# Encoder layer with state-space and neighbourhood-attention heads: seven stretches of work rewritten as four blocks

## The chip, the cores and the metric

One Trainium2 chip, all 8 cores, each with its own share of the work and no exchange between them. The metric is device time in microseconds of the slowest core.

## The reference

One layer over x of 4 x 8192 x 1024. Core c takes batch c // 2 and half s = c % 2; for s = 0 the sequence is turned round, so that each core owns the last 4096 tokens of what it is given and sees the other 4096 as context.

```python
hn = rms_norm(h, norm_pre)
u_s, z_s, q, k, v, z_n = split(hn @ w_in)          # 6 x 512 columns
y_s = s5_bidirectional(u_s, ...)                   # 32 groups x 16 channels, 64 complex states
y_s = gelu(y_s); y_s = y_s * sigmoid(y_s @ w_glu + b_glu) * silu(z_s)
y_n = neighborhood_attention_2d(q, k, v, rpb) * silu(z_n)   # 8 heads, window 8 x 16 on rows of 64
h = h + rms_norm(concat([y_s, y_n]) @ w_out, norm_post)
h = h + sigmoid(h @ w_ple_gate) * rms_norm(p @ w_ple, ple_norm)
```

The state-space part (SSM) scans the whole sequence forwards and backwards; only the owned half of its output is wanted. z_s, q and z_n are wanted for the owned half, k and v for it and a rim of it.

## The kernel before, in words

Seven functions run one after the other. Most end with the block barrier of all engines, and within each the order of every engine is written out by hand; semaphores join them. PSUM banks are handed out by `Banks.take`, which counts fills and reads of each bank.

- `phase_a` (lines 145 to 323): 64 tiles of 128 tokens. ScalarE squares and scales a tile (L223, L225) with POOL's reciprocal root by POW between (L209, L211); TensorE transposes it (L248); VectorE multiplies with npre (L289); TensorE projects to u, and to z_s for the owned half (L262). u is transposed once more (L274) into U, group by group (L316).
- `phase_params` (326 to 515): powers of the diagonal, the B and C matrices and the lag-0 matrices T8, nearly all on VectorE (helpers at L397, L401, L406; RECIPROCAL L449; the mask L499).
- `phase_r1` (518 to 613): for 64 group-directions, matrices of eight lags (L590) and the chunk states (L606), evicted at L566 and L556.
- `phase_scan` (616 to 668): 128 steps in order, each of five to eight small TENSOR_TENSOR on VectorE (L631, L647), with ScalarE filing the history.
- `phase_r2` (671 to 801): for 32 groups, C of seven lags and both directions (L753), Toeplitz matrices (L768), outputs (L780 to L789).
- `phase_s` (804 to 931): GELU and half-GLU, 32 tiles of 128 tokens: transposes (L856, L865), matmul (L874, bias row L875), gate (L923).
- `phase_n` (944 to 1500): one loop of i over query tiles of 128 (two grid rows), with the work of other tiles between the eight heads: scores against four or five key tiles (L1250), Exp (L1137, L1143), product with the bias table's exponential (L1372), weighted values with a column of 2.0 beside each head's 64 value columns (L1265, 65 columns out), a RECIPROCAL of four denominators for a quad of heads (L1385) and the gate (L1386, L1391); transposes of x, mix, p and h1 (L1229); projections (L1340, L1355); output (L1314), its PLE input (L1323), the gate (L1302) and the norms (L1455 to L1466). Weights come by a casting DMA of POOL's queue (L1061, L1066), tiles by SP's queue.

The eviction of the denominators, in the kernel's words:

```python
e.settle(q.reciprocal(out=rd, in_=pv[:, :, 64]))
e.settle(q.tensor_tensor(out=wt[quad][:], in0=zn[...], in1=rd.unsqueeze(2).broadcast_to([128, 4, 64]), op=ALU.mult))
```

## Time and profile before

| what | value |
|---|---|
| median of 3 runs | 2593.72 us (2592.48 to 2594.52) |
| profiled execution, span of the slowest core (3) | 2615.7 us |
| spans of the 8 cores | 2577.3 to 2615.7 us |
| busy: PE / DVE / ACT / POOL | 1522.2 / 1443.5 / 1009.8 / 186.8 us |
| HBM read, written | 115.30 MB, 25.17 MB |

PE is TensorE's matmuls, PEld its weight loads, DVE VectorE, ACT ScalarE, POOL GpSimd, SP the sync engine, whose queue issues DMAs. A share of busy time is a mean over stretches with different limits, so each stretch must be read by itself. For the profiled execution the span is given and no time around it; it is 0.8% above the median of the runs.

### The profile page before, as it was taken

The page shows a single profiled execution, that of the slowest core. Times are in us where ns is not written, and L with a number is a line of the kernel's source. Part 1 is how long each engine was busy: PE and PEld are TensorE (multiplying, and loading weights), DVE is VectorE, ACT ScalarE, POOL GpSimd, SP SyncE. Part 2 cuts the span into 40 slices and gives each one's busy share as a digit, 9 for nine tenths or more (in the row PEclk, how much of TensorE's full clock was granted, in tenths as well). Part 3 has the DMA queues.
Part 4 walks back from the last instruction along what each step waited for, and adds up shares of the span by engine and source line. Part 5 has one row for each costly group of instructions (what it writes and reads, how often), then busy time and mean ns, then how long its engine had stood idle before and what let it go on. Part 6 is the DMA issues. An engine that isn't in the chain of part 4 may idle for free. (4 is left out here: it accounts for less than half of the span.)

```text
span 2615.7 us, 35623 instructions; the slowest of 8 cores (2577.3 to 2615.7 us)
## 1 busy us (share of the span) xinstructions
PE 1522.2 (58%) x11040; PEld 868.0 (33%) x11040; DVE 1443.5 (55%) x2645; ACT 1009.8 (39%) x1939; POOL 186.8 (7%) x435
## 2 busy tenths in 40 slices
PE   3899900004810004655656328888888888898735
PEld 2444400003710003444522114444444444444422
DVE  3665469788976665555523214454545545554533
ACT  5654210102511333333332125465655546564534
POOL 2211000000000000000000220010101001000010
PEclk9777755556965557777755559778787887878767
DMA  6433010000000000000021392111112111111150
GB/s 169 148 119 129 33 38 0 17 0 1 3 1 1 0 10 8 1 1 1 1 57 42 88 169 87 47 59 58 71 51 76 57 57 60 57 50 41 53 79 24
DMA packets 59365, 128.29 MB, mean 49 GB/s; under 512 B 20400, under 2 KB 37296, under 8 KB 53808
## 3 DMA queue, kind: packets, MB, share of 16 engines
q1 hardware_dynamic: 29968, 93.75, 10.8%
q0 software_dynamic: 29216, 32.28, 6.3%
q8 instruction: 95, 1.56, 0.2%
q14 instruction: 86, 0.70, 0.1%
HBM read 115.30 MB, written 25.17 MB: 54 GB/s over the span
## 5 line engine op out<-in xcount | busy, mean ns | idle before, releaser
L753 PE MATMUL ps<-sb_CfS,sb_MMb 128*128 128x128 bf16 x448 | 47.4, 264 | 382.6 <-DVE sb_MMb L737 341.8
L1250 PE MATMUL ps<-sb_QT,sb_KT 64*128 64x128 bf16 x1264 | 166.6, 264 | 149.9 <-ACT sb_PT L1143 96.0
L262 PE MATMUL ps<-sb_wu,sb_hnT 128*128 128x512 bf16 x768 | 214.5, 441 | 0.0
L1372 DVE TENSOR_TENSOR sb_PT<-sb_PT,sb_tab 128x640 bf16<-128x640 bf16 (+1 forms) x256 | 121.9, 484 | 142.0 <-ACT sb_PT L1143 96.0
L1137 ACT ACTIVATE sb_PT<-ps 128x512 bf16<-128x512 f32 x256 | 151.9, 594 | 111.2 <-PE ps L1250 111.2
L1250 PEld LDWEIGHTS ps<-sb_QT,sb_KT 64*128 64x128 bf16 x1264 | 94.8, 112 | 231.6 <-issue 224.2
L753 PEld LDWEIGHTS ps<-sb_CfS,sb_MMb 128*128 128x128 bf16 x448 | 34.9, 117 | 389.4 <-issue 389.4
L1302 PE MATMUL ps<-sb_wgate,sb_h1T 128*128 128x512 bf16 x512 | 160.3, 483 | 1.2 <-DVE sb_h1T L1411 1.2
L389 PE MATMUL ps<-sb_CpS,sb_BnS 128*128 128x128 bf16 x64 | 7.1, 311 | 260.4 <-DVEq L490 260.4
L1355 PE MATMUL ps<-sb_hnTg,sb_wq 128*128 128x512 bf16 (+1 forms) x544 | 119.7, 380 | 21.0 <-DVE sb_V L1476 21.0
L1340 PE MATMUL ps<-sb_wq,sb_hnTg 128*128 128x512 bf16 x528 | 124.5, 390 | 0.0
L1314 PE MATMUL ps<-sb_wout,sb_mixT 128*128 128x512 bf16 x512 | 118.5, 386 | 0.0
L1441 DVE SCALAR_TENSOR_TENSOR sb_et<-sb_sg,sb_et 128x1024 f32<-128x1024 bf16 x32 | 39.2, 1225 | 142.6 <-ACT sb_sg L1177 142.6
L262 PEld LDWEIGHTS ps<-sb_wu,sb_hnT 128*128 128x128 bf16 x768 | 82.1, 110 | 102.8 <-issue 99.9
L289 DVE TENSOR_TENSOR sb_hnT<-ps,sb_npre 128x1024 bf16<-128x1024 bf16 x64 | 78.1, 1220 | 47.3 <-PE ps L248 47.2
L1265 PE MATMUL ps<-sb_V,sb_PT 128*128 128x65 bf16 x1264 | 103.0, 225 | 1.1 <-DVE sb_PT L1372 0.6
L225 ACT ACTIVATE sb_xs<-sb_xin,sb_rs 128x1024 bf16<-128x1024 f32 x64 | 73.5, 1148 | 73.9 <-POOL sb_rs L211 73.9
L697 DVE CAST sb_C<-ps 128x384 bf16<-128x384 f32 x64 | 35.7, 558 | 109.3 <-PE ps L753 109.3
L695 ACT ACTIVATE sb_C<-ps 128x512 bf16<-128x512 f32 x64 | 43.1, 673 | 136.7 <-PE ps L753 136.7
L389 PEld LDWEIGHTS ps<-sb_CpS,sb_BnS 128*128 128x128 bf16 x64 | 6.7, 146 | 260.9 <-issue 260.9
L1302 PEld LDWEIGHTS ps<-sb_wgate,sb_h1T 128*128 128x128 bf16 x512 | 60.3, 123 | 87.2 <-issue 60.0
L874 PE MATMUL ps<-sb_wglu,sb_ygT 128*128 128x512 bf16 x128 | 59.7, 620 | 49.6 <-DVE sb_ygT L914 47.3
(200 smaller groups left out, 3557.9 us busy)
## 6 DMA issues: line engine op xcount, KB each, us to landing
sb_xin<-x_all SPq DMA_DIRECT2D x32, 1024.0 KB, 5.6
sb_xinN<-x_all SPq DMA_DIRECT2D x34, 512.0 KB, 4.9
sb_xr<-x_all SPq DMA_DIRECT2D x32, 512.0 KB, 3.4
out<-sb_et POOLq DMA_DIRECT2D x32, 512.0 KB, 3.0
zs_d<-sb_zst SPq DMA_DIRECT2D x4, 1024.0 KB, 4.0
sb_zsl<-zs_d SPq DMA_DIRECT2D x4, 1024.0 KB, 5.6
mix_d<-sb_mixs SPq DMA_DIRECT2D x4, 1024.0 KB, 4.8
sb_wq<-w_in POOLq DMA_DIRECT2D x32, 128.0 KB, 16.2
```

The source lines that it names most:

```text
L225: q.activation(out=xs[s % 2][:], in_=xt, func=AF.Copy, scale=rs[:, s:s + 1]).then_inc(s_xs, 1)
L262: ins = q.matmul(B.f32(k), lhsT=hnT[hb][:, kt, j, :], rhs=wu[:, kt, c0:c0 + 512], start=(kt == 0), stop=(kt == 7))
L289: B.emptied(k, q.tensor_tensor(out=hnT[(s // 8) % 2][:, :, s % 8, :], in0=pT, in1=npre[:].unsqueeze(2).broadcast_to([128, 8, 128]), op=ALU ...
L753: ins = q.matmul(B.f32(k)[:, xx * 128:(xx + 1) * 128], lhsT=MMb[d][:, a + xx, :], rhs=CfS[:, d * 32 + t, :], start=True, stop=True)
L1137: ins = q.activation(out=PT[h % 4][:, 0:n4, :], in_=B.f32(k)[:, 0:n4 * 128].rearrange("p (a b) -> p a b", a=n4), func=AF.Exp)
L1250: ins = q.matmul(B.f32(k)[:, (n % 4) * 128:(n % 4 + 1) * 128], lhsT=KT[lo:lo + 64, hp, sg3 * 512 + pt * 128:sg3 * 512 + (pt + 1) * 128], r ...
L1265: ins = q.matmul(B.f32(k)[:, (hh % 4) * 65:(hh % 4) * 65 + 65], lhsT=PT[hh % 4][:, n, :], rhs=V[:, sg3 * 4 + pt, hh, :], start=(n == 0), s ...
L1302: ins = q.matmul(B.f32(k), lhsT=h1T[:, kt, :], rhs=wgate[:, kt, half * 512:(half + 1) * 512], start=(kt == 0), stop=(kt == 7))
L1314: ins = q.matmul(B.f32(k), lhsT=mixT[:, kt, :], rhs=wout[:, kt, half * 512:(half + 1) * 512], start=(kt == 0), stop=(kt == 7))
L1340: ins = q.matmul(B.f32(k), lhsT=hT[:, kt, cols], rhs=wq[:, kt, w0:w0 + 512], start=(kt == 0), stop=(kt == 7))
L1355: ins = q.matmul(B.f32(k)[:, 0:512 - x0], lhsT=wq[:, kt, w0 + ct * 128:w0 + (ct + 1) * 128], rhs=hT[:, kt, x0:512], start=(kt == 0), stop= ...
L1372: q.tensor_tensor(out=PT[h % 4][:, 0:n, :], in0=PT[h % 4][:, 0:n, :], in1=tab[:, h * 5:h * 5 + n, :], op=ALU.mult).then_inc(s["prob"], 1)
```

## The change

Inputs are laid out on the host side differently: x comes transposed (feature by token), in tiles of 512 tokens of eight 64-token-apart columns, as f32, and is cast to bf16 by the load on POOL's queue. Results between blocks go through DRAM.

- `block_u`: 16 tiles, other half and owned half in turn. ScalarE squares the bf16 tile, VectorE adds eight slices to one, a matmul with a matrix of 1/1024 gives the mean, ScalarE takes Ln and Exp for the reciprocal root. TensorE multiplies the raw tile with npre-scaled weights; the root is applied at eviction. SSM parameters are made by VectorE and POOL between tiles.
- `block_m`: 17 steps. A step makes the matrices of a pair of groups, the chunk states of 32 tokens each, and a scan by `tensor_tensor_scan` on real numbers after a rotation (`twist`) by sine and cosine tables, rotated back after it (`untwist`). Beside each step stand eight units of k, v, q, z_n projections. The row scale is applied to x by POOL (`normed`).
- `block_a`: attention by query strips of three or four 8-column blocks, for a pair of heads and 8 rows. Values stand beside ones of 2.0 in one 128-column weight, so the sum of weights comes out on 64 partitions, and its reciprocal is taken there for every query.
- `block_t`: GELU and GLU four tiles ahead of output, PLE and gate, 32 tiles of 128 tokens.

```diff
-        phase_a(c, ident, d_ident, U)
...
-        phase_n(c, ident)
+            block_u(c, P)
+            block_m(c, P)
+        X = Tail(c, st0)
+        block_a(c, P, X)
+        block_t(c, P, X)
...
+# block_u, VectorE
+            adds(0)
+            for s in range(16):
+                evict("u", s, 0)
+                if s + 1 < 16:
+                    adds(s + 1)
+                evict("u", s, 1)
+                if s % 2:
+                    evict("z", s, 0)
+                    evict("z", s, 1)
...
+                if s in (1, 2):
+                    powers(s - 1)
+                if s == 4:
+                    coefs(0)
+                if s == 9:
+                    coefs(1)
+                if s in d_chunk:
+                    bchunk(d_chunk[s])
...
+# block_m, POOL, for k in range(18)
+                if k + 1 < 16:
+                    matrices(e, q, k + 1)
+                if k % 2 == 0 and k <= 14:
+                    normed(e, q, k // 2)
+                if k + 1 < 16:
+                    angles(e, q, k + 1)
+                    cosines(e, q, k + 1)
...
+        def normed(e, q, i):
+            wait_xn(e, i)
+            x = xb[xbuf(i)]
+            for h in range(2):
+                xs = x[:, 4 * h:4 * h + 4, :]
+                q.tensor_tensor(out=xs, in0=xs, in1=P.rsn[:, i + 1, :].unsqueeze(1).broadcast_to([128, 4, 512]),
+                                op=ALU.mult).then_inc(s_hn, 1)
...
+            def scan(k):
+                e.settle(q.tensor_tensor(out=wr[:, 0, :], in0=tt[0][:, 0, :], in1=tt[1][:, 1, :], op=ALU.subtract))
+                e.settle(q.tensor_tensor(out=wr[:, 1, :], in0=tt[0][:, 1, :], in1=tt[1][:, 0, :], op=ALU.add))
+                for ri in range(2):
+                    for d, src, dst in ((0, slice(0, 256), slice(0, 256)), (1, slice(256, 384), slice(257, 385))):
+                        n = src.stop - src.start
+                        e.settle(q.tensor_tensor_scan(out=R[:, ri, dst], data0=P.rho[:, d, k:k + 1].broadcast_to([128, n]),
+                                                      data1=wr[:, ri, src], initial=0.0, op0=ALU.mult, op1=ALU.add))
...
+# block_m, TensorE, for k in range(17): B, C, states, T of step k and outputs of k - 1, with units between
+                for dg in range(4):
+                    if k < 16:
...
+                    if dg % 2:
+                        unit(8 * k + dg // 2)
...
+# block_m, VectorE
+                if k < 16:
+                    twist(k)
+                    lag0(k, 0)
+                    lag0(k, 1)
+                unit(8 * k + 4)
...
+# block_a, VectorE
+            def reciprocals(m):
+                n = 256 if m // 4 in (0, 8) else 512
+                ps = B.two[2 + m % 2]
...
+                q.reciprocal(out=rd[m % 2][0:64, 0:n], in_=ps[64:128, 0:n]).then_inc(s_rec, 1)
+                q.reciprocal(out=rd[m % 2][64:128, 0:n], in_=ps[0:64, 512:512 + n]).then_inc(s_rec, 1)
...
+            for n in range(NI + 4):
+                if n < NI:
+                    prob(n)
+                if n >= 6 and n % 4 == 2:
+                    reciprocals((n - 6) // 4)
+                if n >= 7 and n % 4 == 3:
+                    gated((n - 7) // 4)
...
+# block_t, TensorE, for t in range(-4, 33): out(t), transposes of h1(t - 1), ple(t), glu(t + 4), gate(t - 1)
```

## Rows read from the trace of the kernel before

**Rows 1.** The page's first line: span and the spans of all cores.
```profile
span 2615.7 us, 35623 instructions; the slowest of 8 cores (2577.3 to 2615.7 us)
```

**Rows 2.** Stretches: length; busy us of PE, PEld, DVE, ACT, POOL; PEclk; DMA share, GB/s.
```profile
0.00:337.50 337.50, 269.00 (x1536) 138.20 (x1536) 178.40 (x192) 161.09 (x225) 52.46 (x142) 0.83 0.38 119
337.50:626.50 289.00, 7.14 (x64) 6.67 (x64) 234.06 (x346) 14.85 (x12) 0.00 (x0) 0.51 0.02 9
626.50:732.50 106.00, 94.03 (x1536) 79.22 (x1536) 102.04 (x129) 60.59 (x193) 0.00 (x0) 0.97 0.01 2
732.50:984.50 252.00, 0.00 (x0) 0.00 (x0) 165.66 (x706) 50.80 (x129) 0.00 (x0) 0.51 0.02 5
984.50:1311.50 327.00, 190.52 (x1920) 149.51 (x1920) 177.85 (x209) 111.27 (x150) 1.34 (x2) 0.75 0.01 4
1311.50:1486.70 175.20, 103.36 (x384) 36.77 (x384) 52.36 (x96) 46.07 (x53) 0.03 (x1) 0.53 0.15 46
1486.70:2615.70 1129.00, 858.19 (x5600) 457.67 (x5600) 533.17 (x969) 565.15 (x1178) 132.96 (x291) 0.78 0.25 66
```

**Rows 3.** Timeline of TensorE in the first stretch: start, duration, instructions.
```profile
213.74 4.37 PE L262 MATMUL ps<-sb_wu,sb_hnT 128*128 128x512 bf16 x16
...
218.46 4.37 PE L262 MATMUL ps<-sb_wu,sb_hnT 128*128 128x512 bf16 x16
```

**Rows 4.** Busy time and granted clock in three windows, columns as in rows 2.
```profile
1675.00:2480.00 805.00, 692.22 (x4571) 371.72 (x4571) 429.25 (x799) 446.93 (x978) 74.68 (x177) 0.80 0.17 58
208.43:237.37 28.94, 28.94 (x147) 13.76 (x146) 15.07 (x18) 14.12 (x21) 3.69 (x10) 0.80 0.33 110
2143.40:2155.80 12.40, 12.25 (x56) 5.42 (x56) 2.58 (x4) 1.79 (x3) 0.00 (x0) 1.00 0.07 29
```

**Rows 5.** Groups of VectorE by form: busy us, mean ns, idle before.
```profile
L289 DVE TENSOR_TENSOR sb_hnT<-ps,sb_npre 128x1024 bf16<-128x1024 bf16 x64 | 78.1, 1220 | 47.3 <-PE ps L248 47.2
...
L1372 DVE TENSOR_TENSOR sb_PT<-sb_PT,sb_tab 128x640 bf16<-128x640 bf16 x240 | 115.3, 488 | 104.1 <-ACT sb_PT L1143 96.0 <-DVE sb_mixt L1391 7.9
...
L1372 DVE TENSOR_TENSOR sb_PT<-sb_PT,sb_tab 128x512 bf16<-128x512 bf16 x16 | 6.6, 422 | 38.0 <-ACT sb_PT L1137 37.5 <-DVE sb_mixt L1391 0.4
...
L449 DVE RECIPROCAL sb_s_den<-sb_s_den 128x32 f32<-128x32 f32 x2 | 0.7, 353 | 0.2
...
L397 DVE TENSOR_TENSOR sb_s_cre<-sb_s_t,sb_s_den 128x32 f32<-128x32 f32 x2 | 0.4, 192 | 0.2
...
L1385 DVE RECIPROCAL sb_rden<-ps 128x4 f32<-128x4 f32 x64 | 11.2, 175 | 0.0
```

**Rows 6.** Groups of ScalarE by form.
```profile
L1137 ACT ACTIVATE sb_PT<-ps 128x512 bf16<-128x512 f32 x256 | 151.9, 594 | 111.2 <-PE ps L1250 111.2
...
L895 ACT ACTIVATE sb_yg<-sb_ys 128x2048 bf16<-128x2048 f32 x8 | 14.8, 1901 | 0.4
...
L379 ACT ACT_TABLE_LOAD x2 | 2.6, 1283 | 18.4 <-DVE sb_y L427 18.4
```

**Rows 7.** Groups of one-column operations on POOL and VectorE.
```profile
L1071 POOL TENSOR_TENSOR sb_s<-sb_s,sb_nhalfN 128x1 f32<-128x1 f32 x64 | 35.4, 553 | 10.1 <-POOL sb_s L1070 0.9
...
L1070 POOL TENSOR_SCALAR sb_s<-sb_s 128x1 f32<-128x1 f32 x64 | 11.9, 186 | 157.9 <-DVE sb_s L1461 102.0 <-DVE sb_s L1450 55.9
...
L1450 DVE TENSOR_TENSOR sb_s<-sb_s 128x1 f32<-128x1 f32 x32 | 5.1, 159 | 29.3 <-ACT sb_h1b L1194 29.3
```

**Rows 8.** DMA: software queue in 1488:1560, then in 0:40, and one store.
```profile
q0 software_dynamic: 11854, 9.28, 98.6%
...
q0 software_dynamic: 1296, 2.13, 35.5%
...
mix_d<-sb_mixs SPq DMA_DIRECT2D x4, 1024.0 KB, 4.8
```

**Rows 9.** Timeline of SP's queue at the end of `phase_s`.
```profile
1481.23 0.52 SPq L846 DMA_DIRECT2D mix_d<-sb_mixs  x1
...
1486.21 0.34 SPq L1103 DMA_DIRECT2D sb_npre<-npre  x1
```

More of the change, by code:

```diff
@@ new lines, in pool_prog @@
+            for p in range(4):
+                d_x0[p].start(q.dma_start(out=xb[0][:, 2 * p:2 * p + 2, :], in_=xsrc(0)[:, 2 * p:2 * p + 2, :]))
+                d_wu[p].start(q.dma_start(out=wu[:, 2 * p:2 * p + 2, :], in_=dr["wu"][:, 2 * p:2 * p + 2, :]))
+                if p == 0:
+                    e.settle(q.memset(ones[:], 1.0 / D))
+                    e.settle(q.memset(epst[:], EPS))
+                    q.memset(npi[:], -PI).then_inc(s_set, 1)
+            P.d_x[1].start(q.dma_start(out=xb[1][:], in_=xsrc(1)))
@@ new lines, in table, with sp_prog @@
+        def table(hp):
+            return P.x[(21 + hp) % NX][:].rearrange("p a b -> p (a b)")[:, 0:3584]
+        for n in range(NI):
+            B.take(("qk", n), 2 * (n % 2))
+        def sp_prog(q):
+            e = c.sp.on(q)
+            loadq(q, 0)
+            loadk(q, 0)
+            loadk(q, 1)
+            loadz(q, 0)
+            loadq(q, 1)
+            loadk(q, 2)
+            loadz(q, 1)
+            for nm in ("npost", "plen", "bglu"):
+                X.d[nm].start(q.dma_start(out={"npost": X.npost, "plen": X.plen, "bglu": X.bglu}[nm][:], in_=dr[nm]))
+            for i in range(7):
+                e.wait_ge(s_pv, 16 * i + 16)
+                if i + 3 <= 8:
+                    loadk(q, i + 3)
+                loadq(q, i + 2)
+                e.wait_ge(s_rz, 4 * i + 4)
+                loadz(q, i + 2)
@@ new lines, in act_prog @@
+        def act_prog(q):
+            e = c.act.on(q)
+            for n in range(NI):
+                i, hp, s, w, nb = item(n)
+                if n < 16 and n % 4 == 0:
+                    P.d_tab[hp].wait(e, 0)
+                    q.activation(out=table(hp), in_=table(hp), func=AF.Exp).then_inc(s_tab, 1)
+                if n == 16:
+                    d_tab8.wait(e, 0)
+                    q.activation(out=tab8[:], in_=tab8[:], func=AF.Exp).then_inc(s_tab, 1)
+                k = ("qk", n)
+                m = nb * NC8[s] * w
+                B.wait_full(e, k)
+                if n >= 4:
+                    e.wait_ge(s_pv, n - 3)
+                B.emptied(k, q.activation(out=E[n % 4][:, 0:2 * m].rearrange("p (h m) -> p h m", h=2),
+                                          in_=B.pair(k).rearrange("p (h m) -> p h m", h=2)[:, :, 0:m], func=AF.Exp))
```

2658 lines of the change are left out of this document (1343 added, 1315 removed).

## The prediction

> **What bounds the kernel now.** I began with the cores: they differ by 1.5%, so one core tells the story [rows 1]. Then the busy time of each stretch between two blocks [rows 2]: seven stretches, one after the other, with nothing of one beside the next. Only the first (u, z_s) and the last (attention and output) keep TensorE busy, 80% and 76%; they take 338 and 1129 us. The five between take 1149 us, in which TensorE is busy 395 us: VectorE computes the parameters (289), both engines make matrices (106), a scan of 128 steps runs in some 700 tiny VectorE operations (252), VectorE and ScalarE make matrices (327), and the GLU goes token tile by token tile (175). Half of the 2616 us is order, not work.
>
> Durations below are of this execution, whose span is 2615.7 us. The median of the runs is 2593.7 us, 0.8% less; the sum is made in spans and then cut by that.
>
> **The change, part by part.** All seven stretches go; four blocks come. What counts is which engine is the longest in each.
>
> TensorE's price first. Where its queue was always full, 16 matmuls of 512 columns began 4.72 us apart with 8 transposes between [rows 3]: 9216 columns, 0.51 ns each, in a stretch with a granted clock of 0.80 [rows 4]. In another full stretch the clock was 1.00 (2.4 GHz) and 56 took 12.25 us, 0.43 ns [rows 4]. The new blocks load all cores at once as the first did, so I take 0.51 and keep 0.43 as the lower bound; the 0.50 level (1.2 GHz), which rows 2 show in the idle stretches, would need TensorE to wait.
>
> *Block u.* 16 tiles: 512 matmuls for u, 256 for z_s, 16 for the mean of squares, each 512 columns: 784 x 0.263 = 206 us. The 768 transposes of this stretch, the evictions with npre and the second transposition into U are gone, since x comes transposed and the row scale is applied at eviction. VectorE in two tiles: adds 2 x 2.3 (2048, 1024 and 512 bf16 pairs; 640 took 488 ns and 512 took 422 [rows 5], so 158 and 0.52 a pair), six evictions of 1024 from PSUM at 1.22 [rows 5] = 12 us of 25. Its parameter work (two times 10 + 9 us, eight chunks of four passes, 33 us, at 1.22 us for 1024 f32, 158 ns and 1.04 an element) is some 75 us more: total 175, hidden by the 206. ScalarE: squares of 2048, 1.9 each, Ln and Exp 0.6 each, 5 us a tile and, if Ln and Exp want two tables, 2 x 1.28 more [rows 6], hidden in a tile of 8.4 or 16.8. What shows: the start (4 MB of f32 for x and wu, then 2 MB for the next tile) about 22 us; the chain mean, Ln, Exp, squares, adds, mean, which is about as long as an even tile, 8 us; the two powers passes in VectorE's queue, with evictions behind them, 10; the end 4. **250 us.** DMA: the casting queue wrote 9.28 MB of bf16 with 98.6% of 16 engines in 72 us, and 2.13 MB with 35.5% of 40 us [rows 8], so 7 to 8 us for each of the 22 loads of 1 MB, 154 to 176 us; stores of 19 MB at 213 to 330 GB/s (1 MB of mixs landed in 4.8 us [rows 8]) 57 to 89 us more: 211 to 265. It lies beside TensorE, and costs 15 us at its upper end.
>
> *Block m.* 17 steps of 8 units of 8 matmuls: 1088 x 0.263 = 286 us. Each of 16 steps also has SSM matmuls: B 2048 columns, C 2048, states 6144, T 2048, outputs 6144 = 18,432 columns, 9.5 us, 151 in all. The short ones cost their columns only: 1536 of 64 or 128 columns took 94 us of PE in the third stretch, where VectorE was full [rows 2]. Beside a step of 26.3 us: ScalarE 14 evictions (8 us), units (4), three table passes and loads (4) = 16. VectorE: four twists of 384 (2.2), lag0 (2.3), two adds and four scans (2.5 to 5), untwist (2.6), v and n units (3.1) = 13 to 16. No row has a scan; its bounds are one element a cycle, as TENSOR_TENSOR, and the 6 ns of RECIPROCAL, and both stay hidden. POOL gets 14 wide operations with 7168 elements a step (matrices, angles, cosines, half of a normed). No row shows a wide POOL operation. Lower bound: VectorE's rate, 10 us. Upper: POOL's one-column POW takes 3.5 times VectorE's one-column add (553 against 159 ns [rows 7]): 34 us. Nearest is its plain TENSOR_SCALAR, 1.2 times [rows 7]; I take 12 to 20, hidden. What shows: the start, with POOL making the first matrices and normed(-1) while wv lands, 18; T's banks waiting for lag0, which stands behind the twist, 0.8 x 16 = 13; the end 7. **475 us.** The old scan's 252 us becomes four instructions a step.
>
> The Trainium skill (GPSIMD Engine Reference, section Performance versus the Vector engine) has a two-input pass at 1.96 times VectorE's time. By it POOL would have an estimated 19 us a step and the sum would stay.
>
> *Block a.* 144 items, 36 head pairs (28 full, 4 with half and 4 with a quarter of the keys times queries). A full pair: TensorE 7168 columns, 3.7 us. ScalarE four Exps of 768 or 1024, at 594 ns for 512 [rows 6] about 3.8. VectorE: four products at the rate above, 2 x (0.55 + 0.69) = 2.5; **two reciprocals of 512 elements in place of 8 elements in all**. RECIPROCAL of 32 took 353 ns where TENSOR_TENSOR of 32 took 192 [rows 5]: 5.0 ns more an element, so 6.1, and 4 elements in 175 ns from PSUM fit. Two cost 2 x 3.27 = 6.5; two gated products 1.4; then gated waits for POOL's product, 0.7. Together 11.1. So VectorE, not TensorE, sets this block: 28 x 11.1 + 4 x 6.2 + 4 x 5.8 = 359, start 10: **369 us.** Lower bound of a reciprocal: one element a cycle, 0.69 us, then a pair takes 5.3 and the block 190.
>
> The Trainium skill (VectorE: DVE Perf Modes, section First, the fixed hardware budget) has the reciprocal run with a repeat count of 8. At that page's 0.96 GHz this would be an estimated 4.4 us each and 73 us more in the sum; the row of 32 speaks for less.
>
> *Block t.* A step has 40 matmuls of 512 and 8 transposes, 21,504 columns = 11.0 us. Transposes of mix and of p, 18 a tile, are gone; GLU adds 4. VectorE: three passes of 1024 f32 and gate_e at 1.22, four of 512 at 0.69, one h1T copy 0.69: 8.3. In its order it waits for tanh of gate, then for the transposes, then for rs1; from the end of a gate to the last pass I count 10.8 us, just under the 11.0. POOL takes the last add. 32 x 11.0 = 353, four steps ahead 10, tail 13: **376 us.**
>
> Sum: 250 + 475 + 369 + 376 = 1470, and 10 for three block ends (5 us from a block's last store to the next block's first load [rows 9]): 1480. Cut by 0.8%: **1468 us**. Against 2594 that is a factor of 1.77. About 0.2% is what a measurement of this kernel can tell from no change; nothing here is near it.
>
> **The rivals.**
> - *POOL or its SBUF port sets block m.* For it: normed and angles are serial, nothing wide has run on POOL before. If POOL runs at 3.5 times VectorE, 34 us a step instead of 27: +110. If the two engines shut each other out, 2 x 10 + 14 = 34: the same. 1576 us. Against: the plain one-column row. The Trainium skill (GPSIMD Engine Reference, section Specifications) says that the SBUF interfaces are shared with VectorE, which speaks against this change.
> - *The reciprocal is cheap when wide.* Block a 190: 1290 us. For it: only short ones are shown. Against: slope and both rows agree.
> - *Full clock.* At 0.43 ns a column block m loses 73, u 15 (DMA then binds), t 8 (VectorE's chain then binds): 1372 us. For it: 1.00 in the 12 us stretch. Against: 0.80 over 805 us of the last stretch [rows 4].
> - *Loads and stores set block u.* 22 loads of a tile's size and 128 issues of 64 rows of 1 KB on SP, with stores and loads on the same 16 engines, at 20 us a tile: +80, 1548 us.
> - *Slower than before.* POOL's operations in block m would have to cost 13 ns an element, 13 times VectorE's 1.04: a step of 97 us, and 16 x 70 = 1120 us more. Above that rate the change loses. Only the POW row hints at such slow work.
> - *It doesn't do what it says.* The joined ones columns might not remove the denominators' work; they do remove the 65th columns, but the reciprocals grow 128-fold in elements. That is in the forecast.
>
> **How the numbers follow.** Forecast case 0.55, alone 1400 to 1560. POOL or port 0.15, cheap reciprocal 0.07, full clock 0.12, DMA 0.09, slower 0.01, the rest between them 0.01. The range 1350 to 1630 takes in the forecast's bounds, the full clock, POOL and DMA, and leaves out the cheap reciprocal and the tails. Faster 0.985, same 0.005, slower 0.01.
>
> **What would show it.** Right: four stretches near 250, 475, 369, 376 us; in block a VectorE busy over 90% with RECIPROCAL 3.3 us for 512; in m and t TensorE busy over 90% at a clock near 0.80; POOL under 20 us a step in m. Wrong: TensorE waiting for sb_MM or for normed x (POOL), RECIPROCAL near 0.7 or above 4.2 us, a granted clock of 0.95 or more in m, TensorE waiting for x tiles by DMA in u, or a step of t over 12 us with VectorE full.

## The result, and the profile after

The changed kernel takes 1773.92 us (median of 4 runs, 1773.42 to 1778.71) beside 2594.12 us for the kernel before in the same session: a ratio of 0.684, 95% interval 0.683 to 0.685. The forecast was 1468 us with a range of 1350 to 1630. The direction was right, the size was not: the kernel takes 306 us more than forecast, and the time lies outside the range. In some executions the cores of one die run longer at a lower granted clock, which lifts some times below: without it run 7 takes 1745.7 and 1747.1 us, run 9 1773.8 at its lowest, run 15 1772.7 and 1774.1, and of run 1 the execution without it is given (the other took 1714.7).

The busy times of the page after (slowest core; its span is 1777.2 us) with its 40 slices, and the four blocks as stretches. The columns of the second fence are as in [rows 2].

```profile
PE 1139.1 (64%) x6008; PEld 530.7 (30%) x6008; DVE 1130.6 (64%) x1311; ACT 608.3 (34%) x919; POOL 554.4 (31%) x531
...
PE   2777677338878787878423444444317788878886
...
DVE  2788795455657566565137889889864555555564
...
PEclk8887768579899899999755555555557888888898
```

```profile
core 6: us, PE busy (x) PEld busy (x) DVE busy (x) ACT busy (x) POOL busy (x), PEclk, DMA share, GB/s
0.00:317.40 317.40, 207.71 (x784) 84.41 (x784) 218.16 (x254) 87.71 (x75) 92.86 (x78) 0.80 0.76 145
317.40:877.60 560.20, 410.08 (x2528) 219.61 (x2528) 314.73 (x513) 199.57 (x405) 277.31 (x248) 0.87 0.36 98
877.60:1325.00 447.40, 172.83 (x1160) 77.63 (x1160) 356.75 (x288) 133.07 (x150) 49.95 (x44) 0.55 0.26 69
1325.00:1777.20 452.20, 348.52 (x1536) 149.04 (x1536) 240.93 (x256) 187.91 (x289) 134.24 (x161) 0.86 0.31 94
```

Each block is longer than its term of the sum, and by much the same amount: 317 against 250 us, 560 against 475, 447 against 369, 452 against 376. So no single step of the working explains the miss; each block has its own. In [rows 2] VectorE stood out because it worked alone; here, in the second and fourth block, no engine is full (TensorE 73% and 77%, VectorE 56% and 53%). Where no engine is full, much of the time must go into waits of one engine for another, so the views to read next are the waits and the timelines.

**Second block, who holds whom up.** VectorE's and GpSimd's timelines over the same 8 us:

```profile
599.01 3.45 DVE L1117 SCALAR_TENSOR_TENSOR sb_tm<-sb_cst,sb_tm 128x128 f32<-128x128 f32 x1
...
603.31 0.28 DVE L1113 TENSOR_TENSOR sb_tm<-ps,sb_cst 128x128 f32<-128x128 f32 x1
603.70 2.87 DVE L1120 TENSOR_TENSOR sb_Ts<-sb_tm 128x128 bf16<-128x128 f32 x1
```

```profile
598.18 8.24 POOL L811 TENSOR_TENSOR sb_x<-sb_x,sb_rsn 128x2048 bf16<-128x2048 bf16 x2
```

L1117 is a VectorE pass over 128x128; its median time is 352 ns. Here it takes 3.45 us and ends at 602.46, just as GpSimd's first half of L811 (normalising x, 128x2048, two operands in SBUF, 4.12 us each) ends at 602.3. The next pass with two SBUF operands, L1120, starts at 603.70 and ends at 606.57, when GpSimd's second half ends. L1113 between them reads one operand from PSUM and takes its 0.28 us. It is the same with the 128x256 products of the untwist (L1091, four of them) beside the building of MM (L799):

```profile
637.74 5.87 DVE L1091 TENSOR_TENSOR sb_tt<-sb_R,sb_rt 128x256 f32<-128x256 f32 x4
```

```profile
638.11 4.07 POOL L799 TENSOR_TENSOR sb_MM<-sb_cst,sb_sc 128x512 bf16<-128x512 f32 x4
```

Four products that take 2.1 us in a step without MM (at 613.41) take 5.87. Over the whole block the means of these three groups are far above their medians of 426, 352 and 292 ns:

```profile
L1091 DVE TENSOR_TENSOR sb_tt<-sb_R,sb_rt 128x256 f32<-128x256 f32 x64 | 56.8, 888 | 5.9
...
L1117 DVE SCALAR_TENSOR_TENSOR sb_tm<-sb_cst,sb_tm 128x128 f32<-128x128 f32 x32 | 33.7, 1053 | 3.5
L1120 DVE TENSOR_TENSOR sb_Ts<-sb_tm 128x128 bf16<-128x128 f32 x32 | 30.5, 954 | 3.3
```

The Trainium skill (SBUF — State Buffer, section Who interferes with whom) has a VectorE instruction with two SBUF inputs contend with a GpSimd instruction that reads SBUF, and whoever issues first holds the shared ports for the whole instruction; by that page the stall lasts to the end of GpSimd's instruction, and for L1117 and L1120 this trace agrees within 0.2 us.

What TensorE pays, in its own timeline (the eviction of a gate stands behind the untwist in VectorE's queue) and in its waits (us in total, times, longest):

```profile
645.80 3.57 PE L934 MATMUL ps<-sb_x,sb_wk 128*128 128x512 bf16 x8 [4.14 <-DVE sb_zg L1052]
...
650.03 2.18 PE L934 MATMUL ps<-sb_x,sb_wk 128*128 128x512 bf16 x6
```

```profile
PE ps L1015 <- DVE sb_tm L1113: 43.6, 32, 8.7
...
PE ps L934 <- DVE sb_zg L1052: 25.1, 6, 4.2
PE ps L934 <- DVE sb_Vs L1041: 24.4, 14, 3.4
```

TensorE waits 4.14 us for its bank, and the next eight matmuls take 3.57 us, where eight behind no wait take 1.89: the granted clock is at its lower level after the wait. Two steps take 61.6 us (GpSimd's L799 begins at 594.14, 655.59 and 717.25 in every second step), 30.8 each, where the forecast had 26.3 and 0.8 of waits.

**Third block**, VectorE's groups:

```profile
L1356 DVE RECIPROCAL sb_rd<-ps 64x512 f32<-64x512 f32 x28 | 93.8, 3351 | 0.0
...
L1366 DVE TENSOR_TENSOR sb_mixn<-ps,sb_rd 64x512 bf16<-64x512 f32 x56 | 59.5, 1063 | 32.0 <-POOL sb_rd L1259 31.2
```

RECIPROCAL is nearly as forecast (3351 ns, forecast 3270), the gated product is not (1063, forecast 690). From 940 to 1240 us VectorE is 88% busy, a little under the 90% that were named as a sign.

**Fourth block**, one step of TensorE and VectorE, then the waits of the block:

```profile
1500.11 1.03 PE L1584 MATMUL ps<-sb_x,sb_wglu 128*128 128x512 bf16 x4
...
1501.37 0.69 DVE L1615 SCALAR_TENSOR_TENSOR sb_x<-sb_tzs,sb_x 128x512 bf16<-128x512 bf16 x1 [3.07 <-ACT sb_tzs L1516]
...
1502.23 0.69 DVE L1618 SCALAR_TENSOR_TENSOR sb_x<-sb_x 128x512 bf16<-128x512 bf16 x1 [0.17 <-DVE sb_x L1615]
...
1502.84 0.68 DVE L1624 COPY sb_h1T<-ps 128x1024 bf16<-128x1024 bf16 x1
...
1503.78 5.30 PE L1594 MATMUL ps<-sb_wgate,sb_h1T 128*128 128x512 bf16 x16 [2.64 <-DVE sb_h1T L1624]
```

```profile
DVE sb_x L1615 <- ACT sb_tzs L1516: 111.1, 29, 13.4
...
PE ps L1594 <- DVE sb_h1T L1624: 73.3, 32, 2.9
```

TensorE is through with the GLU at 1501.1 and starts on the gate at 1503.78. What it waits for is a copy of 0.68 us (L1624). Its input, the transposes, was there already; it stands in VectorE's queue behind the GLU's two products L1615 and L1618, and those wait for ScalarE's tanh, itself behind a square and a GELU. The gate's 16 matmuls then take 5.30 us, where they take 3.62 behind a short wait (run 3 below). A step takes 13.5 us here, 12.9 on average.

**First block**, TensorE's waits and VectorE's and GpSimd's work before the longest of them:

```profile
PE ps L401 <- DVE sb_ssum L459: 66.3, 9, 13.3
...
PE ps L430 <- DVE sb_ust L474: 7.3, 3, 3.8
```

```profile
215.20 0.69 DVE L441 TENSOR_TENSOR sb_P<-sb_P,sb_m 128x512 f32<-128x512 f32 x1
...
217.37 3.64 DVE L441 TENSOR_TENSOR sb_sq<-sb_sq 128x2048 bf16<-128x2048 bf16 x2
217.90 2.56 POOL L348 TENSOR_TENSOR sb_m1p<-sb_Wre,sb_par 128x1024 f32<-128x1024 f32 x1
...
221.18 1.99 DVE L459 TENSOR_TENSOR sb_ssum<-sb_sq 128x512 bf16<-128x512 bf16 x1 [0.17 <-DVE sb_sq L441]
...
223.42 0.59 PE L401 MATMUL ps<-sb_ssum,sb_ones 128*128 128x512 bf16 x1 [13.25 <-DVE sb_ssum L459]
```

The mean of a tile (L401) waits 13.25 us for VectorE's sums. Ahead of those stand some 30 passes over the parameters (202.8 to 215.9 us, about half of them 0.19 us long and 0.30 apart; the last of them is in the fence), then the sums themselves, held up again by GpSimd's products (3.64 us for what took 2.01 with GpSimd's products left out, in run 13 below, and 1.99 instead of 0.43).

### The profile page after: what moved, and what is told of

Read it like the earlier page. It is cut to its first block and busy times, and to the rows that moved or that the text cites. A ratio compares the mean times of both kernels' runs of the same rounds, so it can differ in the third digit from the quotient of the medians.

```text
span 1777.2 us, 20494 instructions; the slowest of 8 cores (1760.3 to 1777.2 us)
## 1 busy us (share of the span) xinstructions
PE 1139.1 (64%) x6008; PEld 530.7 (30%) x6008; DVE 1130.6 (64%) x1311; ACT 608.3 (34%) x919; POOL 554.4 (31%) x531
## 5 line engine op out<-in xcount | busy, mean ns | idle before, releaser
L1320 PE MATMUL ps<-sb_E,sb_Vb 128*128 128x256 bf16 (+3 forms) x544 | 116.1, 355 | 230.2 <-DVE sb_E L1349 218.0
L1276 ACT ACTIVATE sb_E<-ps 128x1024 bf16<-128x1024 f32 (+5 forms) x144 | 116.6, 814 | 302.1 <-PE ps L1299 301.5
L1594 PE MATMUL ps<-sb_wgate,sb_h1T 128*128 128x512 bf16 x512 | 159.6, 482 | 73.3 <-DVE sb_h1T L1624 73.3
L1482 POOL TENSOR_TENSOR sb_et<-sb_et,sb_h 128x1024 f32<-128x1024 f32 x32 | 75.2, 2349 | 243.3 <-DVE sb_et L1604 243.3
L430 PE MATMUL ps<-sb_x,sb_wu 128*128 128x512 bf16 x480 | 129.9, 439 | 0.6 <-DVE sb_ust L474 0.6
L1349 DVE TENSOR_TENSOR sb_E<-sb_E,sb_x 128x1024 bf16<-128x1024 bf16 (+3 forms) x128 | 71.1, 593 | 63.6 <-ACT sb_E L1276 61.5
L1594 PEld LDWEIGHTS ps<-sb_wgate,sb_h1T 128*128 128x128 bf16 x512 | 58.7, 119 | 174.0 <-issue 146.7
L934 PE MATMUL ps<-sb_x,sb_wk 128*128 128x512 bf16 x288 | 87.2, 457 | 34.5 <-DVE sb_zg L1052 25.1
L1357 DVE RECIPROCAL sb_rd<-ps 64x512 f32<-64x512 f32 (+1 forms) x36 | 107.8, 2995 | 1.1
L1356 DVE RECIPROCAL sb_rd<-ps 64x512 f32<-64x512 f32 (+1 forms) x36 | 107.8, 2996 | 0.1
L1299 PE MATMUL ps<-sb_Qb,sb_Kb 64*128 64x256 bf16 (+3 forms) x544 | 70.9, 354 | 50.9 <-DMA sb_Kb<-k_d 48.3
L1366 DVE TENSOR_TENSOR sb_mixn<-ps,sb_rd 64x512 bf16<-64x512 f32 (+1 forms) x72 | 69.1, 960 | 37.6 <-POOL sb_rd L1259 36.5
L1615 DVE SCALAR_TENSOR_TENSOR sb_x<-sb_tzs,sb_x 128x512 bf16<-128x512 bf16 x32 | 22.1, 692 | 111.1 <-ACT sb_tzs L1516 111.1
L811 POOL TENSOR_TENSOR sb_x<-sb_x,sb_rsn 128x2048 bf16<-128x2048 bf16 x18 | 73.9, 4123 | 0.0
```

Source lines behind the costliest of these rows:

```text
L430: ins = q.matmul(B.pair(k)[:, (ct % 2) * 512:(ct % 2) * 512 + 512], lhsT=w[:, kt, ct * 128:(ct + 1) * 128], rhs=x[:, kt, :], start=(kt == ...
L811: q.tensor_tensor(out=xs, in0=xs, in1=P.rsn[:, i + 1, :].unsqueeze(1).broadcast_to([128, 4, 512]), op=ALU.mult).then_inc(s_hn, 1)
L934: ins = q.matmul(B.f32(k), lhsT=W[nm][:, kt, cs], rhs=x[:, kt, :], start=(kt == 0), stop=(kt == 7))
L1276: B.emptied(k, q.activation(out=E[n % 4][:, 0:2 * m].rearrange("p (h m) -> p h m", h=2), in_=B.pair(k).rearrange("p (h m) -> p h m", h=2)[ ...
L1299: ins = q.matmul(B.pair(k)[:, 512 * h + kb * nq:512 * h + kb * nq + nq], lhsT=Kb[(i + kb) % 3][rows, hp, 128 * s:128 * s + 128], rhs=rhs, ...
L1320: ins = q.matmul(ps[:, o0:o0 + c7], lhsT=lhsT, rhs=E[n % 4][:, x0:x0 + c7], start=(n % 4 == 0 and kb == 0), stop=(n % 4 == 3 and kb == nb ...
```

## The experiments

Each run changes one block, unless said otherwise. The blocks follow one another behind barriers, so a block's stretch can be compared in the traces besides the timed medians. Stretches are those of the slowest core of each profile. Marks for the stretches: the last product of the first block starts at 304.0 us (in eight kernels with this block unchanged between 295.7 and 304.0, median 297.5); from the second block's first product to the first scores 576.8; from there to the first GLU product 435.5; from there to the end 442.9.

**1. Less work for GpSimd in the second block.** Left out: the normalisation of x from the second strip on and MM from the third step on. GpSimd keeps the passes for the angles, and is busy for 98 us of 400 to 700 us where it was busy for 154.

```diff
 def matrices / normed:
+    if k >= 2:  (normed: if i >= 0)
+        q.engine_nop().then_inc(s_mm, 1)
+        continue
```

> Second block (SSM beside projections): GpSimd leaves out the normalisation of x (from the second strip on) and the building of MM (from the third step on); so x enters unnormalised and the matrices are old ones. Theory, VectorE's products of two SBUF tiles stand still while GpSimd runs a product of two SBUF tiles: the 128x256 products of the untwist (mean 888 ns) fall to 530 ns, lag 0's 128x128 ones (mean 1053 and 954 ns) to 350 and 290 ns, TensorE's waits for the evictions of values and gates (49 us) go, and the block falls by 60 to 110 us from 560. Rival, the waits come from the order of VectorE's queue alone (scan and untwist between two evictions): durations fall, but the block by less than 25 us. Rival, durations are what the shapes cost: nothing changes in either.

Measured: one execution, 1683.3 us, 90.6 less; the stretch fell from 576.8 to 488.3, by 88.5 us. VectorE's groups and TensorE's waits:

```profile
L1097 DVE TENSOR_TENSOR sb_tt<-sb_R,sb_rt 128x256 f32<-128x256 f32 x64 | 28.3, 441 | 5.9
...
L1123 DVE SCALAR_TENSOR_TENSOR sb_tm<-sb_cst,sb_tm 128x128 f32<-128x128 f32 x32 | 13.4, 420 | 3.5
L1126 DVE TENSOR_TENSOR sb_Ts<-sb_tm 128x128 bf16<-128x128 f32 x32 | 12.9, 405 | 3.3
```

```profile
PE ps L1021 <- DVE sb_tm L1119: 32.6, 32, 1.7
...
PE ps L940 <- DVE sb_zg L1058: 1.2, 4, 0.7
...
PE ps L940 <- DVE sb_Vs L1047: 0.2, 1, 0.2
```

888 ns became 441, 1053 became 420, 954 became 405, and the 49.5 us of waits for evictions became 1.4. So the hold-up is worth 88 us, as much as the block missed by, though not every term was right without it: the waits for T's banks (32.6 us) are what the forecast had taken for 13, and the matmuls cost less than it had (below).

**2. The same work on VectorE.** This computes everything.

```diff
 VectorE, start of step k:
+    matrices(e, q, k + 1, (0, 1)); normed(e, q, k // 2, (0,))   (x in even steps)
     unit(8 * k + 1)
+    matrices(e, q, k + 1, (2, 3)); normed(e, q, k // 2, (1,))
 GpSimd:
-    matrices(e, q, k + 1); normed(e, q, k // 2)
```

> Second block: VectorE, not GpSimd, normalises x and builds MM, in the stretch at the start of each step in which it sat idle for 7 to 10 us (the whole result is computed). The run with GpSimd's work left out shortened the block by about 88 us. Theory, what costs is that GpSimd's two-input products and VectorE's hold each other up, not the amount of work: VectorE does 8 halves-worth of passes itself (two of 128x2048 at about 2.1 us every second step, four of 128x512 at 0.6 us every step) in its idle time, the untwist's products fall back to 0.43 to 0.53 us, and the block falls by 50 to 90 us. Rival, VectorE fills up: about 5 us a step more on an engine busy for 19 of 31, so evictions come late in other places and the block falls by less than 30 us, or grows.

Measured: 1685.2 us (1683.5 to 1687.8), ratio to the kernel before 0.650 (0.649 to 0.651): 88.7 us less. The stretch is 482.9 us. VectorE is given work, and the block gets shorter by all that leaving the work out gave (93.9 us against 88.5):

```profile
400.00:700.00 300.00, 272.98 (x1859) 153.59 (x1857) 230.55 (x421) 147.25 (x301) 102.65 (x114) 0.98 0.43 121
```

These are 300 us of steps (columns as above): TensorE 91% busy at 0.98, VectorE 77%. So the amount of work was not what cost. VectorE needs 2.41 us for 128x2048 where GpSimd took 4.12.

**3. The copy first, in the fourth block.**

```diff
   gate_e(t - 2)
+  h1T copy of trn(t - 1)
   two GLU products of z
-  h1T copy of trn(t - 1)
```

> One edit of the last block (tail): VectorE copies the transposed rows (L1624) right after the gate product instead of behind the two GLU products that wait for ScalarE. Theory, order of one queue: a step of 13.5 us holds 2.7 us in which TensorE waits for that copy, and the first eight gate matmuls behind the wait then run at the half clock (0.425 us instead of 0.213, 1.7 us); both go, a step takes 9.5 to 10.5 us, and the block falls by 75 to 125 us from 452. Rival, a full chain through ScalarE and POOL (squares, powers, STT, add, transpose) sets the step: the wait moves to the transposes or to the output bank, and the block falls by less than 20 us. Rival, my prediction's TensorE price of 0.51 ns a column holds: a step of 11.0 us, the block falls by about 60 us.

Measured: 1726.1 us (1725.1 to 1728.0), ratio 0.664 (0.660 to 0.669): 47.8 us less; the stretch fell by 43.5. The waits for the copy went from 73.3 us to 4.0 in the whole block (1.1 in the lines below, from 1350 to 1700 us) and the gate's matmuls from 5.30 to 3.62 us. The gain is less than the 75 to 125 us of the theory and the 60 of the second rival, as waits behind another order took its place:

```profile
PE ps L1554 <- DVE sb_x L1654: 35.2, 7, 5.2
...
PE ps L1554 <- DVEq L1637: 22.1, 15, 3.8
...
PE ps L1594 <- DVE sb_h1T L1615: 1.1, 3, 0.5
```

**4. The third GLU product first as well.** TensorE's output product of every fourth step waits for it (L1654, 35.2 us in seven waits).

> Last block: as the run with the copy ahead, and the third GLU product (L1654, which writes mixs) also goes ahead of the three passes over the output rows. Theory, in the run with the copy ahead TensorE still waits 5 us in every fourth step for this product (37 us in seven waits): they go, and against that run the block falls by a further 25 to 45 us (about 75 to 95 against the changed kernel). Rival, the pass over the output rows, put off by 0.7 us in each of 32 steps, is on the chain that sets the step (the output bank is waited for in 15 steps): against that run the block falls by less than 10 us or grows by up to 20.

Measured: 1710.2 us (1708.8 to 1712.5), ratio 0.660 (0.659 to 0.661), 16 us less than run 3; the stretch is 377.7 us, 21.7 less than in run 3 (25 to 45 were expected) and 65.2 less than after the change. The waits for L1654 fell from 37.2 to 2.0 us, those for the output bank rose from 22.1 to 48.0: the pass over the output rows stands one product of 0.69 us further back, as the rival had it, and takes part of the gain.

**5. Reciprocals on ScalarE, third block.**

```diff
-  VectorE: reciprocal(out=rd[0:64], in_=ps[64:128, 0:n]); reciprocal(out=rd[64:128], in_=ps[0:64, 512:512 + n])
+  ScalarE: activation(Ln) of both halves into rd; activation(out=rd, in_=rd, func=AF.Exp, scale=-1.0)
```

> Third block (attention): the reciprocals of the denominators are made by ScalarE as exp(-ln(x)), two Ln of 64x512 and one Exp of 128x512, instead of two RECIPROCAL of 3351 ns on VectorE. Theory, VectorE is the bound of this block (90% busy): of a pair's 12.2 us 6.7 go from VectorE, ScalarE gains about 1.8, the next bound is TensorE or ScalarE at 6 to 8 us a pair, and the block falls by 110 to 190 us from 447. Rival, the chain weighted sums, reciprocal, gate product on GpSimd, product back (two PSUM pairs in turn) sets the pair: it is shortened by 5 us only where it is not hidden, and the block falls by less than 60 us. Rival, ScalarE changes tables between Ln and Exp at 1.28 us each: two changes a pair, and the block falls by 50 to 90 us.

Measured: 1600.0 us (1599.7 to 1601.2), ratio 0.616 (0.613 to 0.619): 174.0 us less. The stretch fell from 435.5 to 263.7. No table is loaded between Ln and Exp. From 950 to 1050 us, where a full pair takes 6.7 us instead of 12.3:

```profile
950.00:1050.00 100.00, 83.15 (x511) 35.95 (x510) 68.80 (x91) 78.81 (x106) 17.29 (x15) 0.50 0.24 92
```

ScalarE is 79% busy and TensorE 83%, at the lower level of its granted clock.

**6. A straight gated product, third block** (mixn's tokens then stand in another order, and the output is another one).

```diff
-  out=mixn[...]"p (j c r)"[..., r0:r0 + nr], in0=ps"p (c r j) -> p j c r", in1=rd"p (c r j) -> p j c r"
+  out=mixn[rows, hp, 64 * r0:64 * (r0 + nr)], in0=ps[rows, ...], in1=rd[rows, 0:64 * nr]
```

> Third block: the gated product reads and writes its 512 columns in order instead of transposing them on the way (so mixn's tokens stand in another order and the output is another one). Theory, the stride of the access and not the amount costs: 1063 ns fall to about 690 (the value I had counted), 0.75 us a pair on the engine that bounds the block, and the block falls by 18 to 25 us from 447. Rival, a product of a PSUM and an f32 SBUF operand over 64 partitions costs 1063 in any order: nothing changes.

Measured: one execution, 1750.6 us, 23.4 less; the stretch fell by 22.9 us.

```profile
L1366 DVE TENSOR_TENSOR sb_mixn<-ps,sb_rd 64x512 bf16<-64x512 f32 x56 | 38.5, 688 | 32.1 <-POOL sb_rd L1259 31.2
```

The stride costs 375 ns of 1063; what is left is the 690 of the forecast to 2 ns.

**7. The tail's weights loaded later, third block.** GpSimd starts tab8 behind the second pair and wglu, wout, wple, pT and wgate behind the fifth to eleventh.

> Third block: GpSimd starts the casting loads of the tail's weights (and of tab8) during the block instead of ahead of the loads of keys, values and queries. Theory, these loads share the 16 DMA engines with the first keys and values, so TensorE waits for them (36 us from the last product of the block before, 12 more for the values): the first scores come 10 to 20 us earlier, the values are not waited for, and the block falls by 15 to 30 us from 447. Rival, what is waited for is the stores and the four tables for the scores' factors (Exp over 128x3584, 3.2 us each, ahead of the first scores): less than 8 us.

Measured: 1755.1 us (1745.7 to 1765.3), ratio 0.676 (0.671 to 0.681): 18.9 us less; 27 to 28 less in its two lower executions. From the second block's first product to the first GLU product it is 986.5 us instead of 1012.3, 25.8 less. TensorE's wait for the first keys fell from 36.4 to 27.6 us, that for the values (12.1) is gone.

**8. First block, the mean behind half a tile.** TensorE multiplies mean(s) after the first half of tile s.

> First block (u, z): TensorE multiplies the mean of a tile behind the first half of that tile's u instead of ahead of the whole tile. Theory, order of TensorE's queue: its 66 us of waiting for the summed squares go, less what shows up as waits of evictions for the reciprocal roots; the block falls by 40 to 70 us from 317. Rival, VectorE's work (218 us busy of 317, with spells of parameters) is what is late: TensorE then waits as long for the evictions to free its banks, and the block falls by less than 15 us. Rival, the transfers of x (share of the DMA engines 0.76) set it: TensorE waits for x and the block falls by less than 25 us.

Measured: 1761.9 us (1761.1 to 1769.2), ratio 0.679 (0.675 to 0.683): 12.0 us less. The waits for the sums fell from 66 to 36 us, those for evictions rose from 7 to 31. That is far under the 40 to 70 us of the theory, and what the first rival said (less than 15).

**9. First block, squares and sums a tile ahead.**

> First block: the squares of the next tile go ahead of this tile's root on ScalarE, and their sums ahead of this tile's evictions on VectorE, so that the mean of a tile is summed a tile early. Theory, the miss of this block is that the sums stand behind evictions and spells of parameters in VectorE's queue: TensorE's 66 us of waits for them go but for 20, and the block falls by 30 to 50 us from 317. Rival, VectorE is late as a whole (as the run with the mean later showed: waits moved from the sums to the evictions, and the block fell by only 14): the waits move to the evictions, and the block falls by less than 15 us.

Measured: 1782.4 us (1773.8 to 1800.8), ratio 0.686 (0.685 to 0.688): nothing gained. The last product starts at 307.1. TensorE's waits for the sums fell from 66 to 51 us, those for evictions rose from 7 to 20; the theory fell, and the rival (less than 15 us) holds.

**10. First block, less work for GpSimd; 11. less for VectorE.** Left out: GpSimd's C products of six chunks, or VectorE's B products of six chunks.

> First block: GpSimd leaves out the C parameters of six of the eight chunks (three products of 128x1024 f32 each, 45 us of its work); the matrices of those are then old ones. Theory, as in the second block, VectorE's two-input passes (squares' sums of 2048 columns at a mean of 1.51 us, the B chunks' products at 1.35 to 2.17 us) are held up by GpSimd's: they fall to 1.2 and 1.2 us, TensorE's waits for the summed squares fall, and the block falls by 15 to 40 us from 317. Rival, the spells of parameter work on VectorE are long by themselves: the durations fall and the block by less than 10 us.

> First block: VectorE leaves out the B parameters of six of the eight chunks (three products and one scaling of 128x1024 each, some 42 us of its work at the durations of the changed kernel); those matrices are then old ones, GpSimd keeps its part. Theory, VectorE's queue is late because of these spells, which stand between the evictions and the next sums: TensorE's longest waits (10 to 13 us each, six of them) go and the block falls by 25 to 45 us from 317. Rival, what is late is the chain mean, root, squares, sums itself and GpSimd's holding up: the block falls by less than 12 us.

Measured, one execution each: 1756.6 and 1762.6 us, the last product at 286.4 and 288.5, 11 and 9 us before the median mark. With GpSimd's products left out the sums of 2048 took 1218 ns instead of 1513 and the Wim products 1455 instead of 2168, so the hold-up is there, but worth less than in the second block. TensorE still waited 68 and 60 us for the sums. By the time of its one execution run 10 gained 17 us, within the 15 to 40 of its theory, and run 11 gained 11, under the 25 of its own.

**12. First block, the parameter passes spread between the evictions.**

> First block: VectorE's parameter passes (powers, coefficients, B chunks) are issued in two or four pieces a tile between the evictions instead of in one spell at a tile's end; the chunks come one tile later. Same work. Theory, an unbroken spell of 10 to 14 us ahead of the next sums is what TensorE waits for: of its 66 us of waits for the sums 25 to 40 go and the block falls by 20 to 40 us from 317. Rival, the chain mean, root, squares, sums (9 to 10 us against an even tile of 7) sets the even tiles whatever VectorE does besides: less than 10 us. Rival, VectorE's total (218 us busy with GpSimd's holding up) is late anywhere: the waits move to the evictions, less than 10 us.

Measured: 1760.3 us (1757.9 to 1787.4), ratio 0.675 (0.670 to 0.680): 13.6 us less, less than the theory gave; the waits for the sums are as long in all (68.7 us).

**13 and 14. Three of these at once, and four.** One execution each: mean later, passes spread and GpSimd's products left out (13), VectorE's left out too (14).

> First block: the mean later, VectorE's parameter passes spread, and GpSimd's C products of six of eight chunks left out, together (those matrices are old ones). Theory, VectorE's lateness is one cause with three parts: their single gains (14, 14, 18) add to 40 to 50 us, and the last product of the block starts at 255 to 265 us instead of 304. Rival, a floor lies under them, the chain mean, root, squares, sums at about 9 us a tile and the start of 35 us: they overlap and give 20 to 32 us.

> As the run beside it, and VectorE leaves out the B products of six of eight chunks as well. Theory: a further 8 to 15 us, and TensorE's waits for the sums and for the evictions are together under 30 us. Rival (the floor): less than 4 us more, and the waits for the sums stay above 30 us.

Measured: 1745.1 and 1762.2 us, the last product at 274.6 and 271.4, so 23 and 26 us before the median mark. (The time of run 14 is no measure of its edit: its second block, which is unchanged, took 591 us on the slowest core where run 13 has 574.) By the same mark the single runs gave 7, 11, 11 and 9, which add to 29 and 38. The fourth gave 3 us more on top of the three, and TensorE's waits for the sums are 40.7 us in it, above the 30 of the rival; so both signs of the floor came. The slowest core can mislead by some us here: with the median of the eight cores in its place the last product starts at 297.2 after the change, 268.0 in run 13 and 267.9 in run 14, 29 us for either and nothing for the fourth edit; the single runs then gave 9, 13, 18 and 13, which add to 40 and 53. The waits of run 13:

```profile
PE ps L404 <- DVE sb_ssum L470: 36.1, 7, 13.9
...
PE ps L415 <- DVE sb_wu L571: 22.8, 3, 17.3
...
PE ps L433 <- DVE sb_ust L485: 18.3, 9, 5.0
...
DVE sb_ust L485 <- DMA u_d<-sb_ust: 11.9, 2, 11.6
```

Two things stay. TensorE waits 22.8 us for wu at the start, which was in the forecast. And late in the block VectorE waits 11.6 us in one go for the store of its own tile to u_d (20.1 us in run 14; the changed kernel has no such wait): at 232 and 253 us SP's eight issues of 64 KB take 10.6 and 9.0 us, where four groups of eight between 148 and 193 us take 4.3 to 5.6. No run tried the stores by themselves.

**15. The seam of the first two blocks.** GpSimd's copies of the roots tile by tile, wk scaled earlier, ScalarE's first rotation table behind its first evictions.

> Two edits at the seam of the first and second block: GpSimd copies the roots of each tile into the table for the second block as they come (not 8 us of copies at the end) and VectorE scales wk a tile earlier; ScalarE makes the first rotation table behind the first evictions instead of ahead of them. Theory, the seam holds 13 us behind the last product of the first block and 28 us ahead of the second unit of the next, and these two orders are half of it: 12 to 25 us fewer in all. Rival, the stores of the first block and GpSimd's start (identity copies, MM, x) hold the seam open: less than 6 us.

Measured: 1784.6 us (1772.7 to 1812.3), ratio 0.687 (0.680 to 0.694): nothing gained. The trace shows what stood in the way: ScalarE's second table, right behind the first, waited 21 us for GpSimd's angles, with the evictions of T behind it.

**16 and 17. All repairs that leave the result complete.** Runs 2, 4, 5, 7, 8 and 15; then with run 12 and the second table put later.

> All repairs of the orders together: mean behind the first half of a tile, seam as in the run before this, x and MM on VectorE, reciprocals on ScalarE, late weights, copy and third GLU product first. The result is complete. If they add, from 1774 us: 12 + 15 + 89 + 174 + 20 + 64 = 374, so 1400 us; the theory that each block has a bound of its own says they add within 15 us (1385 to 1415). Rival, the faster blocks meet a common limit (the granted clock falls with more activity, or the transfers of the tail's weights now fall into a shorter third block): 1430 to 1480.

> All repairs as before, with the parameter passes spread and ScalarE's second rotation table put behind its evictions of the first step; the result is complete. The run with all repairs took 1408 us. Theory: spreading adds 15 to 30, the seam 5 to 10, so 1370 to 1390 us. Rival, the later mean and the spreading remove the same waits: 1393 to 1408.

Measured: 1408.1 us (median of 5, 1406.8 to 1451.2), ratio 0.542 (0.540 to 0.544), and 1401.0 us (median of 5, 1399.3 to 1462.6), ratio 0.537 (0.534 to 0.540). The single gains (12, 0, 89, 174, 19, 64) add to 358 and 366 came; with the 27 of run 7's lower executions they add to 366. Run 17 is 7 us below run 16: its last product of the first block starts 1.7 us earlier, and the second block's stretch is 5.3 shorter. So the spreading adds next to nothing to the later mean (the rival), and most of the 7 us, as far as one trace of each tells, go with the later second table. The second of these by stretches (first block with its seam; second to the first scores; third; fourth):

```profile
core 2: us, PE busy (x) PEld busy (x) DVE busy (x) ACT busy (x) POOL busy (x), PEclk, DMA share, GB/s
0.00:307.10 307.10, 194.96 (x769) 80.73 (x785) 208.66 (x256) 87.81 (x75) 98.16 (x99) 0.88 0.76 151
307.10:777.50 470.40, 382.23 (x2479) 211.87 (x2529) 326.67 (x594) 204.43 (x407) 144.64 (x154) 0.92 0.44 121
777.50:1023.00 245.50, 177.27 (x1161) 79.36 (x1163) 149.97 (x216) 184.34 (x261) 41.49 (x45) 0.50 0.45 122
1023.00:1399.80 376.80, 304.98 (x1505) 138.32 (x1534) 267.54 (x256) 181.33 (x284) 152.67 (x160) 0.95 0.34 108
```

## Why the prediction was wrong, step by step

**TensorE's price, 0.51 ns a column: right as a sum, for another reason.** With the hold-ups gone a step of the second block takes 25.0 us for 51,200 columns (run 2) and one of the fourth 10.85 us for 21,504 (run 4), 0.49 and 0.50 ns a column. But TensorE then runs at 0.98 to 0.99 of its clock, where 512 columns begin 0.213 us apart (0.42 ns), and the rest is waits. I had read 0.80 as a rate that the chip grants; in the changed kernel the stretches at the lower level stand behind waits. In the lines shown, a wait of 4.14 us so cost twice, once as itself and once in the eight matmuls behind it (1.7 us more), and one of 2.64 us cost the gate's 16 matmuls 1.7 us more. Not every wait does: in run 4, behind waits of 1.55 to 1.8 us in nearly every step, four matmuls take 1.02 us, at the upper level. That the price came out right as a sum is luck.

**Block u, 250 against 317 us.** The terms that failed are the chain (8) and the powers passes (10). All parameter passes, not the powers alone, stand between sums and evictions in VectorE's queue; I had called 75 us of them hidden because VectorE's total of 175 was below 206. Its total came to 218, and the sum of an engine's work says nothing of when it is done. TensorE's waits for the sums and for evictions are 73.6 us, where the forecast had 18: 56 of the 67 us. The block's end is 13 us (4 forecast; weights 9.7 and copies 7.9 beside each other), another 9. The wait at the start was right (22.9 us, forecast 22). Of the 56 the runs removed 26 to 29; adding the singles would have claimed more. What sets the floor under the rest, the chain or the stores, stays open.

**Block m, 475 against 560.** "POOL gets 12 to 20 us a step, hidden" failed in its second half. Its 277 us make 17.3 us a step, within the bounds. TensorE waited for GpSimd only at the start of the block (18.1 us for MM, 9.4 for x), but VectorE's passes were held up by it, and the evictions with them. The rival "if the two engines shut each other out" had this mechanism, within a case of 0.15 together with a slow GpSimd; its price, both engines' times added to 34 us a step, was too high, since what was held up are the passes with two SBUF operands (30.8 us measured). Runs 1 and 2 show the cause: 88 and 94 us, once with the work left out and once with it on VectorE. The step without the hold-up, 25.0 us, lies 2 us under the forecast of 26.3 and 0.8; in it two errors of opposite sign meet, the matmuls' price and the waits for T's banks (2.0 us a step, not 0.8). The Trainium skill (GPSIMD Engine Reference, section Performance versus the Vector engine) has 1.96 times VectorE's time for a two-input pass; here 4.12 against 2.41 us is 1.7, and the rate was not what decided.

**Block a, 369 against 447.** VectorE as the bound and RECIPROCAL at 3.3 us were right; run 5 shows the bound. What failed are sizes of terms. The first is "two gated products 1.4": they took 2.1 a pair, and run 6 shows that the order of access is the cause: 56 x 0.375 = 21 us. The wait for GpSimd's product was 1.1 us, not 0.7, another 11. The start, up to the first product with the values, was about 35 us (forecast 10): GpSimd's casting loads of the tail's weights share the DMA engines with the first keys and values, and putting them later took 26 us off (run 7, by its stretch). The eight short pairs took 6.7 us instead of 6.0. A full pair so took 12.3 us instead of 11.1. The terms make 28 x 1.2 = 34, then 6 and 25, 65 of the 78; the rest was not looked into. The Trainium skill (VectorE: DVE Perf Modes, section First, the fixed hardware budget) has a repeat count of 8 for the reciprocal; the estimate of 4.4 us that the prediction worked out from it doesn't hold here: 3.35 was measured.

**Block t, 376 against 452.** The step that failed is "from the end of a gate to the last pass I count 10.8 us". I had counted VectorE's passes in its order, and left out that two of them wait for ScalarE, whose queue has a square and a GELU ahead of the tanh; the copy that TensorE needs stood behind. Run 3 removes it, run 4 the next order, and the stretch from the first GLU product on, 442.9 us after the change, takes 378 us, near the forecast. The 9 us ahead of that product, from the block's start, were in no term of the block.

**The range.** It failed because its cases were alternatives, one bound at a time. But all four blocks missed, by 67 to 85 us each and all to the same side. In three of them what was missed are waits that no engine total shows; in the third block it is the size of single terms. Of the signs of being wrong that the prediction named, one came: a step of the fourth block over 12 us (12.9 on average). It came with VectorE 53% busy, not full.

## What to carry to other kernels

When a plan moves work from one engine to another, write each engine's queue out in order and, for every instruction that another engine needs, ask what stands before it and for whom that waits; an engine at half load can set the time, as the place of a copy of 0.7 us did here for 48 us. On the evidence of this case, don't count GpSimd's two-operand passes in SBUF as hidden beside VectorE's; moving them to VectorE, some 6 us a step more for it, gained 89 us. For a sum of stages, let the range take in misses of the same sign in all of them.

## What was not expected of the hardware

- The stretch of run 5 shows TensorE 83% busy over 100 us at a granted clock of 0.50, while the second block in run 2 at 91% has 0.98. Its matmuls there are of 192 and 256 columns, the scores over 64 rows. What of it keeps the clock at 1.2 GHz was not tried.
- RECIPROCAL takes 6.25 ns an element wide (512 less 256: 1.60 us), and exp(-ln x) on ScalarE over the same data about 1.8 us a pair instead of 6.7 on VectorE, with no table load between the two functions.
- TENSOR_TENSOR_SCAN took 693 ns for 256 columns and 426 for 128 in run 2 (765 and 530 beside GpSimd's products), 2.1 ns an element. The untwist's product of 256 columns took 426 ns at the median, and that of 384 columns (L1076) 559: 1.04 ns an element.
- Reordering on the way costs VectorE half as much again: 1063 against 688 ns for 64x512.
